# Two decay products and four subtractions from the identity move from VectorE to GpSimd

**Profiler page.** How to read it: one execution, slowest core, us unless ns; L and a number is a source line. 1 busy time by engine, 2 the same in 40 slices (tenths; PEclk the granted TensorE clock), 3 DMA queues, 4 the chain that set the end, 5 groups by cost and what they waited for, 6 DMA issues and landing times.

```text
span 987.0 us, 15698 instructions
## 1 busy us (share of the span) xinstructions
PE 975.7 (99%) x6734; PEld 846.2 (86%) x6734; DVE 602.5 (61%) x738; ACT 478.1 (48%) x647; POOL 39.2 (4%) x38
## 2 busy tenths in 40 slices
PE   8999999999999999999999999999999999999998
PEld 6899988978888888999888888889999888888886
DVE  2688987766665454786754545465876663645444
ACT  3584367464343435543354343446655563435343
POOL 0000560010000000100000000000000000000000
PEclk9999999999999999999999999999999999999999
DMA  9767224776767364546543646454643344554521
GB/s 341 291 227 262 82 88 163 273 240 215 270 221 284 128 214 170 183 165 215 206 160 139 230 153 218 166 203 158 220 150 129 142 146 177 184 200 171 214 86 43
DMA packets 32020, 185.70 MB, mean 188 GB/s; under 512 B 3088, under 2 KB 5584, under 8 KB 11600
## 3 DMA queue, kind: packets, MB, share of 16 engines
q1 hardware_dynamic: 30416, 180.37, 51.2%
q0 software_dynamic: 832, 3.17, 1.0%
q10 hardware_dynamic: 704, 1.17, 0.3%
HBM read 183.62 MB, written 1.07 MB: 187 GB/s over the span
## 4 chain that ended last, share of the span: by engine, by line
PE 96%; DMA 1%; DVE 1%; ACT 1%; SPq 0%; issue 0%; DVEq 0%
PE bank L1740 50%; PE acc L1740 42%; PE bank L2346 1%; DMA X_inv<-stream 1%; PE bank L2124 1%; PE acc L1842 0%; PE bank L1842 0%; DVE X_inv L1465 0%; PE bank L2204 0%; ACT inv_b L852 0%; PE bank L2017 0%; SPq L582 0%; PE acc L2124 0%; DVE w_lo L1224 0%; ACT norm_tmp L863 0%
## 5 line engine op out<-in xcount | busy, mean ns | idle before, releaser
L1108 DVE TENSOR_TENSOR w_lo<-raw,w_hi 128x2048 fp32r<-128x2048 f32 x143 | 324.5, 2288 | 143.7 <-ACT w_hi L697 143.5
L1740 PE MATMUL bank<-w_hi,h_parts 128*128 128x512 f32 x1056 | 333.4, 391 | 1.3 <-DVE h_parts L1186 1.3
L697 ACT ACTIVATE w_hi<-raw 128x2048 fp32r<-128x2048 f32 x143 | 269.5, 1909 | 101.1 <-PE acc L1740 71.0
L1740 PEld LDWEIGHTS bank<-w_hi,h_parts 128*128 128x128 f32 x1056 | 198.2, 188 | 44.1 <-issue 1.7
L1740 PE MATMUL bank<-w_lo,h_parts 128*128 128x512 f32 x528 | 205.5, 389 | 0.0
L1740 PE MATMUL acc<-h_parts,w_hi 128*128 128x256 f32 x928 | 171.4, 286 | 1.3 <-DVE w_lo L1224 0.8
L1740 PEld LDWEIGHTS acc<-h_parts,w_hi 128*128 128x128 f32 x928 | 143.6, 190 | 6.8 <-issue 3.3
L1740 PE MATMUL acc<-h_parts,w_lo 128*128 128x256 f32 x464 | 131.4, 283 | 0.0
L1740 PE MATMUL acc<-w_hi,o_hi 128*128 128x512 f32 x296 | 119.1, 402 | 0.0
L1740 PEld LDWEIGHTS bank<-w_lo,h_parts 128*128 128x128 f32 x528 | 99.2, 188 | 19.9
L1740 PE MATMUL acc<-w_hi,o_lo 128*128 128x512 f32 x296 | 115.6, 391 | 0.0
(11 more groups left out here) (363 smaller groups left out, 988.7 us busy)
## 6 DMA issues: line engine op xcount, KB each, us to landing
raw<-stream SPq DMA_DIRECT2D x159, 1024.0 KB, 5.1
raw<-stream SPq DMA_DIRECT2D x6, 512.0 KB, 10.6
AT<-stream SPq DMA_DIRECT2D x2, 1024.0 KB, 11.6
qkT<-stream SPq DMA_DIRECT2D x2, 1024.0 KB, 12.8
X_inv<-stream SPq DMA_DIRECT2D x2, 1024.0 KB, 13.7
keys_queries<-stream SPq DMA_DIRECT2D x4, 512.0 KB, 12.4
t_tables<-t_scratch POOLq DMA_DIRECT2D x1, 2048.0 KB, 10.5
x_res<-x_in SPq DMA_DIRECT2D x2, 512.0 KB, 5.3
```

What stands on the lines that cost most here:

```text
L697: act.activation(high_of(w), raw_of(r), ACT.Copy).then_inc(s.hi_ready, 1)
L1108: dve.tensor_tensor(low_of(w), raw_of(weight_load(w)), high_of(w), ALU.subtract).then_inc(s.lo_ready, 1)
L1740: return pe.matmul(o, l, r, start=start, stop=stop, skip_group_check=True)
```

**Timings so far.**

| | before |
|---|---|
| time, median of 3 runs | 986.72 us (985.66 to 987.68) |
| time of the profiled execution | 988.8 us |
| its span in the profile | 987.0 us |
| TensorE matmul busy | 975.7 us (99%) |
| VectorE busy | 602.5 us (61%) |
| ScalarE busy | 478.1 us (48%) |
| GpSimd busy | 39.2 us (4%) |
| DMA | 188 GB/s in the mean |
| mean granted TensorE clock | 0.996 |

**Task.**

```python
G = jnp.cumsum(g, axis=-1)
decay = jnp.exp(jnp.where(causal, G[..., :, None] - G[..., None, :], -jnp.inf))
kb = k * beta[..., None]
A = jnp.where(strict, jnp.einsum('bhncd,bhnsd->bhncs', kb, k) * decay, 0.0)
L = A + jnp.eye(CHUNK, dtype=A.dtype)
rhs = jnp.concatenate([v * beta[..., None], kb * jnp.exp(G)[..., None]], axis=-1)
sol = lax.linalg.triangular_solve(L, rhs, left_side=True, lower=True, unit_diagonal=True)
...
q_dec = q * jnp.exp(G)[..., None]
```

**Patch.** GpSimd makes `kbgT` and `qdT`, ahead of its products with the decay, and subtracts the four masked tiles from the identity, after all four masks. VectorE does neither any more. The semaphores and what they count stay as they were; GpSimd's wait for `row_scaled` falls away.

```diff
             four = lambda b: b.rearrange("p (i c) -> p i c", i=4)
+            pool.wait_ge(s.big_read_act, big_reads(BIG_INDEX["eg"], "act"))
+            pool.wait_ge(s.big_read_dve, big_reads(BIG_INDEX["q23"], "dve"))
+            pool.tensor_tensor(kbgT[:, :, :], kbT[:, :, P:T], eg, ALU.mult).then_inc(s.row_scaled, 1)
+            pool.tensor_tensor(qdT[:, :, :], qT[:, :, P:T], eg, ALU.mult).then_inc(s.row_scaled, 1)
             pool.wait_ge(s.masks_loaded, 16)
             pool.wait_ge(s.head_rms, 1)
             for gi in range(4):
...
                 pool.tensor_tensor(four(XT[:, gi, :]), four(AT[:, gi, :]), level_mask[0].unsqueeze(1).broadcast_to([P, 4, P]),
                                    ALU.mult).then_inc(s.x_masked, 1)
-            pool.wait_ge(s.row_scaled, 1)
+            for gi in range(4):
+                pool.wait_ge(s.x_masked, gi + 1)
+                pool.tensor_tensor(four(XT[:, gi, :]), ident.unsqueeze(1).broadcast_to([P, 4, P]), four(XT[:, gi, :]),
+                                   ALU.subtract).then_inc(s.xt_ready, 1)
...
             link(dve.tensor_tensor(kds[:, 1, :], kds[:, 1, :], hsv[:, 0, 0:8], ALU.mult))
-            dve.wait_ge(s.big_read_act, big_reads(BIG_INDEX["eg"], "act"))
-            wait_read("q23")
-            dve.tensor_tensor(kbgT[:, :, :], kbT[:, :, P:T], eg, ALU.mult).then_inc(s.row_scaled, 1)
-            dve.tensor_tensor(qdT[:, :, :], qT[:, :, P:T], eg, ALU.mult).then_inc(s.row_scaled, 1)
...
-            for gi in range(4):
-                dve.wait_ge(s.x_masked, gi + 1)
-                dve.tensor_tensor(four(XT[:, gi, :]), ident.unsqueeze(1).broadcast_to([P, 4, P]), four(XT[:, gi, :]),
-                                  ALU.subtract).then_inc(s.xt_ready, 1)
             for _ in range(EARLY_BLOCKS):
                 accumulate(at)
                 at += 1
```

**Estimate beforehand.** The prediction took TensorE, busy for 99% of the span, to bound the kernel. It added 1.2 us of TensorE waiting for the subtracted tiles to 986.7 us, giving 987.9 us, range 986.0 to 989.9 us.

**After the run.** Change in run time: +0.20%.

| | before | after |
|---|---|---|
| time, median of 22 runs each | 987.12 us (985.64 to 989.02) | 988.78 us (987.34 to 990.15) |
| ratio, 95% interval | | 1.0020 (1.0014 to 1.0025) |
| profiled execution: its time, its span | 988.8, 987.0 us | 988.53, 986.7 us |
| mean granted TensorE clock in it | 0.996 | 1.000 |
| GpSimd busy | 39.2 us | 50.3 us |

The account below looks back on a forecast made before the run.

Parts of the forecast that it names:

- TensorE bounds the kernel here: Whole kernel: TensorE is busy for 99% of the span and has a queue of ready matmuls where the change acts.
- only its wait for the subtracted tiles counts: At TensorE's transposes from 121.04 us on, 2.20 us for all four: what counts is whether TensorE waits for these tiles.
- the two products with decay cost and bring nothing: Before 102.07 us GpSimd had been idle for 41.17 us, so two more products fit; TensorE reads both far later.
- GpSimd stands still under VectorE's accumulation: GpSimd's product at 107.38 us took 2.42 against 1.28 us while VectorE accumulated; two such operations now lie on the subtractions.
- one subtraction before VectorE's pair (accumulation and split) and three behind it: One done before 116.3 us, three after 120.6 us at 1.0 to 1.25 us each; last ready at 123.6 to 124.4 us.
- TensorE's wait: At the last subtracted tile, wanted at about 122.7 us: TensorE stands 0.9 to 1.7 us, 1.2 us in the sum.
- The outcome named as the most likely: Whole kernel: time within 0.2% of before, chance 0.66, against 0.27 for slower and 0.07 for faster.
- nothing later gives the loss back: After the transposes: no later part of the kernel recovers TensorE's wait of 0.9 to 1.7 us.

**Why the prediction was right.**

The main cause of the 1.7 us is that GpSimd's four subtractions and VectorE's operations with two operands in SBUF run one after the other (the four took 9.11 us instead of the 5.05 us that they take undisturbed), and that a subtraction takes 1.26 us on GpSimd against 0.68 us on VectorE. The moved work did not run beside VectorE's work (the accumulation of a block of modulation weights and the split of a weight), it lengthened a common queue by about 2.3 us. Its order changed too: the accumulation and the split now got in ahead of the last two subtractions. Against TensorE's first transpose of the four tiles the last subtracted tile came 3.9 us later (3.05 us behind it instead of 0.85 us ahead), and TensorE had about 2.5 us of this to spare, since it takes that tile last. It shows as 0.93 + 0.60 us in which TensorE waits for the third and fourth subtracted tile, where it waited for none before. With VectorE's two operations replaced by equally long ones that have one operand in SBUF, the four subtractions took 5.05 us, TensorE did not wait for them, and the time was that of before (987.05 against 986.75 us).

The Trainium skill, page "SBUF — State Buffer", section "Who interferes with whom", says that a VectorE instruction with two SBUF inputs contends with a GpSimd instruction that reads SBUF. The Trainium skill, same page, section "Summary: rules for kernel authors", says that the second one to issue is then blocked until the first finishes. The traces agree: the subtractions took 5.05 us beside operations with one SBUF input and 9.11 us beside those with two, and one that began during the accumulation ended about 1.1 us after it, near the 1.26 us that it needs by itself.

Step by step:

- That TensorE bounds the kernel here, and that only its wait for the subtracted tiles counts, held: its transposes of the four tiles took 1.62 us longer, the time 1.66 us by the medians.
- That the two products with decay cost and bring nothing fits, within 1 us either way. Moved alone they gave 987.16 us against 986.78 us, a ratio of 1.0001 (0.9991 to 1.0011); the subtractions moved alone gave 1.0025 (1.0016 to 1.0034) and carry the whole cost.
- That GpSimd stands still under VectorE's accumulation, read from one product that took 2.42 instead of 1.28 us, held, and was the step that decided the forecast. It stands still under the split as well.
- The forecast let GpSimd complete one subtraction before VectorE's pair (accumulation and split) and three behind it. In fact the engines took turns: GpSimd got in between the accumulation and the split, which was held up in its turn and took 3.37 instead of 2.28 us, and two were left behind it. The last tile was ready at nearly the same time either way, which is luck in part: one subtraction more was done by the end of the split, and that end came 1.1 us later than forecast.
- The term that was sized too small is TensorE's wait: 0.9 to 1.7 us was forecast with 1.2 us in the sum, and 1.53 us was measured. With this the 987.9 us that were forecast fall 0.9 us short of the 988.78 us measured; most of the rest is the level of the time before, 987.12 us over 22 runs instead of 986.72 us over 3. The outcome named as the most likely, a change of at most 0.2%, was met at its very edge (ratio 1.0020, 1.0014 to 1.0025), and that is luck too.
- That nothing later gives the loss back held. What the forecast did not see is that another order of the same work need not help: with VectorE's pair held back until the subtractions were done, these took 5.04 us and TensorE did not wait for them, but the pair, now alternating with GpSimd's next masks, ended at 125.67 us, TensorE waited 1.39 us for VectorE's update of the inverse, and the time was 988.96 us. With VectorE's pair cut into quarters TensorE did not wait for the tiles either, but 1.19 us for that update, and the time was 988.02 us. The forecast looked at one deadline of the common queue, and there are two.

**What to carry to other kernels.**

Before moving an elementwise operation from VectorE to GpSimd, look at how many operands of either engine's neighbouring instructions lie in SBUF: where both have two, as here, count the two engines as one queue, into which the operation goes with GpSimd's longer time (here 1.26 instead of 0.68 us). A GpSimd operation with one operand in SBUF was not tried. That VectorE is busy for only 61% of the span and GpSimd for 4% says nothing about this. A GpSimd row that is long while VectorE runs a large operation, as the single 2.42 us product here, is the sign to look for, and a recorded duration contains the time in which the instruction was held up.

**What the runs showed of the hardware.**

- VectorE's writes to SBUF alone do not hold GpSimd up, two operands in SBUF do: in the kernel before, GpSimd made four masks in 5.00 us while VectorE wrote products of 128x512 to SBUF that had one operand in PSUM, and beside VectorE's accumulation of 128x2048, with two operands in SBUF, one product of GpSimd took 2.42 instead of 1.28 us.
- The two engines take turns although VectorE has its next instruction ready: GpSimd's subtraction came between the accumulation and the split. With VectorE's operations in quarters every turn was shorter, the quarters took up to 2.01 us with the wait (0.68 us the shortest), and the four subtractions took 6.39 us.
- TensorE's granted clock falls in some profiled executions after a wait, and not in others. When TensorE had waited 1.39 us with VectorE's pair held back, 16 matmuls took 1.98 us against 1.10 us elsewhere, about what half the clock (1.2 instead of 2.4 GHz) gives, and the clock granted from 128 to 135 us was 0.76 in the mean; after its waits of 0.93 and 0.60 us in the changed kernel it stayed at 1.00. It was 0.83 from 150 to 160 us before, and 1.00 there after, behind a wait of 1.0 us in both: 24 matmuls took 3.31 us there before and 1.80 us after. Such a fall is worth 1.5 us, nearly the whole effect of the change, so one span of each kernel does not tell them apart. The effect itself is not made of such falls: among executions with a mean clock of 0.999 or more the median was 986.47 us before (22 of 35) and 988.70 us with the subtractions moved alone (6 of 11).
